# Reordering the loads, squares and evictions of the first three token groups in an encoder kernel

## The diff under test

The first x tiles are requested ahead of the gain vector. One Square on a scalar tile is issued on ScalarE ahead of the first group's squares. Group 1's four squares go before the key projections, and group 2's among group 1's projections; the statistics and first scalings of group 1 are issued before the key projections of group 0. Transposes of tiles 0 to 11, apart from tile 1, are evicted on VectorE. `warm_pe` gets 44 + 4 + 4 + 4 matmuls instead of 24 + 6.

```diff
+        load_x(0)
         k.dma("sp", gvec, gvecs_d[0:1, :].partition_broadcast(128), writes=[gvecB])
-        load_x(0)
...
-            evac(hnT[:, :, tl * 128:(tl + 1) * 128], bb.rearrange("p (a b) -> p a b", a=8), [bankB[bi]], [hnTB[tl]], eng=("act" if n % 2 else "dve"))
+            evac(hnT[:, :, tl * 128:(tl + 1) * 128], bb.rearrange("p (a b) -> p a b", a=8), [bankB[bi]], [hnTB[tl]], eng=("act" if n == 1 or (n > 11 and n % 2) else "dve"))
...
+        k.op("act", lambda: nc.scalar.activation(out=eps_t[:, 1:2], in_=EPS_AP, func=AF.Square), reads=[epsB])
         squares(0)
         rstd(0)
         apply(0)
         apply(1)
-        warm_pe(24)
+        warm_pe(44)
         do_tr(0)
+        warm_pe(4)
         do_tr(1)
+        squares(1)
+        warm_pe(4)
         do_tr(2)
-        warm_pe(6)
+        warm_pe(4)
         do_tr(3)
-        square1(1, 0)
-        square1(1, 1)
...
             if g == 0:
-                proj_k(0)
-                square1(1, 2)
-                proj_k(1)
-                square1(1, 3)
                 rstd(1)
                 apply(4)
                 apply(5)
+                proj_k(0)
+                proj_k(1)
                 proj_v(0)
                 do_tr(4)
                 proj_v(1)
                 do_tr(5)
+                square1(2, 0)
+                square1(2, 1)
                 proj_q()
                 k.dma("pool", wzT, wzT_d.rearrange("(g p) d -> p g d", p=128), reads=[xtB[0][1]], writes=[wzTB])
+                square1(2, 2)
+                square1(2, 3)
                 do_tr(6)
                 do_tr(7)
-                squares(2)
                 rstd(2)
```

## The computation

```python
def rms_norm(x, g):
    xf = x.astype(jnp.float32)
    y = xf * lax.rsqrt(jnp.mean(xf * xf, axis=-1, keepdims=True) + RMS_EPS)
    return (y * g.astype(jnp.float32)).astype(x.dtype)

def even_mixer(h, w_in, w_out, rel_table, lambdas, subln_g, lam_init):
    z = h @ w_in                                                     # (B, S, 2048)
    zf = z[..., :FOURIER_WIDTH]
    ...
    f = fourier_mix(zf)            # real part of a 2-D DFT over positions, channels
    ...
    a = diff_attention(q, k, v, rel_table, lam, lam_init, subln_g)
    return jnp.concatenate([f, a], axis=-1) @ w_out
...
# each layer: h = h + mixer(rms_norm(h)); h = h + swiglu(rms_norm(h)); layer 1 mixes by gating
```

## Baseline

| What | Value |
|---|---|
| Median of three runs | 1981.17 us (1979.89 to 1981.32) |
| The profiled execution: time; span of its slowest core | 1981.21 us; 1979.9 us |
| TensorE busy, share of the span | 93% |
| VectorE, ScalarE, GpSimd busy | 41%, 46%, 8% |
| TensorE's share of the chain that ended last | 80% |
| TensorE busy, 0 to 100 us | 64.67 us of 100 |
| TensorE busy, 100 to 150 us | 47.28 us of 50 |

### Its profile

One profiled execution on the slowest core, in us unless ns is written; L12 is line 12 of the kernel. 1 busy time (PEld: TensorE's weight loads), 2 busy tenths in 40 slices (PEclk: granted clock), 3 DMA queues, 4 the chain that ended last, 5 costly groups with the idle time before them and its releaser, 6 DMA issues.

```text
span 1979.9 us, 35974 instructions; the slowest of 8 cores (1972.6 to 1979.9 us)
## 1 busy us (share of the span) xinstructions
PE 1846.3 (93%) x12563; PEld 999.5 (50%) x12741; DVE 810.9 (41%) x1698; ACT 903.4 (46%) x1225; POOL 149.9 (8%) x176
## 2 busy tenths in 40 slices
PE   5797999999999987799999999899999999999997
PEld 3575555577655654544444444444444444444443
DVE  3583454455555654742222211323645122212145
ACT  3563788888878889612200112145653131011121
POOL 0000000000000000012200111012031211001100
PEclk7899999999999999999999999999999999999999
DMA  9324122000324001358830563233033886036512
GB/s 235 112 65 79 52 57 47 24 2 7 104 62 154 14 24 29 55 76 110 114 54 11 64 86 43 43 48 60 12 43 43 106 118 86 1 43 85 76 69 103
DMA packets 137054, 129.49 MB, mean 65 GB/s; under 512 B 9777, under 2 KB 116529, under 8 KB 136882
## 3 DMA queue, kind: packets, MB, share of 16 engines
q0 software_dynamic: 112544, 69.22, 26.6%
q1 hardware_dynamic: 24338, 57.96, 9.2%
HBM read 187.97 MB, written 8.39 MB: 99 GB/s over the span
## 4 chain that ended last, share of the span: by engine, by line
PE 80%; ACT 7%; issue 6%; DVE 5%; DMA 2%; DVEq 0%; ACTq 0%; SPq 0%
PE psum L1254 15%; PE psum L1256 15%; PE psum L1277 15%; PE psum L1023 9%; PE psum L982 5%; PE psum L1416 3%; PE psum L1408 3%; PE psum L871 2%; ACT arena L1006 2%; PE psum L787 2%; ACT arena L1004 2%; PE psum L1361 2%; ACT arena L1009 1%; PE psum L727 1%; PE psum L800 1%
## 5 line engine op out<-in xcount | busy, mean ns | idle before, releaser
L1254 PE MATMUL psum<-arena 128*128 128x512 bf16 x1378 | 330.8, 380 | 1.8 <-issue 0.2
L1260 ACT ACTIVATE arena<-psum 128x512 f32<-128x512 f32 x176 | 104.9, 597 | 498.5 <-PE psum L1254 485.3
L1256 PE MATMUL psum<-arena 128*128 128x512 bf16 x1382 | 329.9, 379 | 1.4
L1023 PE MATMUL psum<-arena 128*128 128x129 bf16 x4096 | 316.5, 222 | 4.9 <-DVE arena L1010 3.2
L1277 PE MATMUL psum<-arena 128*128 128x512 bf16 x1378 | 307.0, 381 | 1.7 <-issue 0.2
L1023 PEld LDWEIGHTS psum<-arena 128*128 128x128 bf16 x4096 | 250.8, 98 | 114.1 <-issue 79.2
L1261 DVE TENSOR_TENSOR arena<-psum,arena 128x512 bf16<-128x512 f32 x176 | 121.3, 691 | 453.7 <-PE psum L1256 439.1
L1004 ACT ACTIVATE arena<-psum 128x1024 bf16<-128x1024 f32 x244 | 243.4, 1024 | 63.7 <-PE psum L983 56.5
L982 PE MATMUL psum<-arena 64*128 64x512 bf16 x512 | 175.6, 383 | 49.5 <-ACT arena L1006 21.1
L1256 PEld LDWEIGHTS psum<-arena 128*128 128x128 bf16 x1408 | 137.7, 98 | 166.2
L1254 PEld LDWEIGHTS psum<-arena 128*128 128x128 bf16 x1408 | 137.9, 98 | 165.8 <-issue 1.4
(11 more groups left out here) (122 smaller groups left out, 1612.9 us busy)
## 6 DMA issues: line engine op xcount, KB each, us to landing
arena<-w POOLq DMA_DIRECT2D x88, 512.0 KB, 8.2
arena<-x SPq DMA_DIRECT2D x48, 512.0 KB, 7.3
arena<-w POOLq DMA_DIRECT2D x44, 256.0 KB, 9.8
arena<-dft SPq DMA_DIRECT2D x8, 1024.0 KB, 6.3
out<-arena SPq DMA_DIRECT2D x16, 512.0 KB, 2.7
arena<-wown SPq DMA_DIRECT2D x8, 576.0 KB, 4.4
arena<-wfo SPq DMA_DIRECT2D x8, 512.0 KB, 7.8
arena<-w_uv POOLq DMA_DIRECT2D x4, 1024.0 KB, 15.3
```

The costliest lines, as they stand in the source:

```text
L1023: return lambda: nc.tensor.matmul(psum[:, c0:c0 + 129], lhsT=P_[:, idx * 128:(idx + 1) * 128], rhs=Vp[h // 2][:, kt, h % 2, 0:129], start= ...
L1254: k.group("pe", [(lambda kk=kk: nc.tensor.matmul(bank(b1), lhsT=w13[sl][:, 0, kk, jj * 128:(jj + 1) * 128], rhs=hnT_[:, kk, ts], start=(kk ...
L1256: k.group("pe", [(lambda kk=kk: nc.tensor.matmul(bank(b3), lhsT=w13[sl][:, 1, kk, jj * 128:(jj + 1) * 128], rhs=hnT_[:, kk, ts], start=(kk ...
```

## Measured

Change in run time: -0.52%.

The changed kernel takes 1971.57 us (median of six runs) against 1981.14 us before (six runs): 0.9948 times as long, 95% interval 0.9934 to 0.9963. Two of the six runs, above 2080 us, fell into a disturbed state and are left out of the ratio; the other four took 1969.19 to 1972.24 us. The profiled execution took 1970.89 us, and its slowest core, now core 0, spans 1969.6 us.

What follows compares the result with a forecast made beforehand. The prediction took the start of each group's statistics chain to pace the opening, with TensorE the limit afterwards. Group 2's 13 us less about 1 us for group 3 gave 1981.2 - 12 = 1969 us, range 1963 to 1976.

Steps and rivals of the forecast that it cites:

- The chain that paces the opening: Opening, no engine full: the start of each group's statistics sets the pace; for groups 1 and 2 the squares release it.
- Group 0, 1.5 us from an earlier x and an early table load: First token group: loading the table early and requesting x ahead of the gain vector brings it forward by about 1.5 us.
- Group 1, about 8 us: Second token group: squares no longer alternate with key evictions, so statistics start near 27 us instead of 34.81.
- Group 2, 13 us: Third token group: four squares move among group 1's projections, hiding most of some 5 us; 13 us gained by 53.94.
- Group 3, whose x was to come late: Fourth token group: with DMA engines 88% busy its x cannot come much earlier; this takes back about 1 us of 13.
- Evictions on VectorE: Five transposes' evictions moved to VectorE, at most 1.01 us each, lengthen its chain; named within the path to slower.
- Fillers may raise the clock sooner: Opening on TensorE: filler matmuls run in its waits and may raise its clock sooner; no size given.
- The path to slower: Opening: late x for groups 2 and 3, squares holding back evictions, longer VectorE chain: 1986 us; chance of slower 0.04.

## Afterwards

### Why the prediction was right, and where it was off

**The main cause of the gain is the new order of squares and statistics on ScalarE and VectorE; the evictions on VectorE, measured together with the filler matmuls, are the second.** The kernel went from 1981.14 to 1971.57 us (ratio 0.9948). With the old order of squares and statistics put back alone the ratio was 0.9975, and attention, which starts 10.8 us sooner with the whole change (mean over the cores), started only 5.1 us sooner. With the old evictions and filler matmuls put back the ratio was 0.9970 and attention 3.2 us later than with the whole change (with the fillers alone put back, 0.9951 and 1.3 us). With the old start put back, x requested behind the gain vector and no early table load, the ratio was 0.9940 and attention 0.6 us sooner. The intervals of 0.9975 and 0.9970 overlap; the mean span of the cores over the runs behind these ratios separates them better: 1970.4 us with the old order and 1968.7 with the old evictions and fillers, against 1965.3 with the whole change. The losses at attention add up to 5.7 + 3.2 - 0.6 = 8.3 of 10.8 us; the other 2.5 us are no single part's and were not followed further.

**The forecast, 1969 us from a sum of 12 us, held: the medians differ by 9.6 us, and the ratio makes it 10.3. That it came so near is partly luck, since two terms were off in opposite directions.** The sum was 13 us for group 2 less 1 us for group 3. Step by step:

- *The chain that paces the opening* was named rightly: squares, then a group's statistics, scaling and transposes, with TensorE waiting. And as forecast, the later stages, which TensorE fills, kept the gain: 10.8 us at the start of attention, 10.5 us in the mean span of the cores.
- *Group 0, 1.5 us from an earlier x and an early table load*: its statistics did start 1.8 us sooner, but that was worth nothing at the end. With the old start, statistics of groups 0 and 1 were 1.6 us later and those of group 2 not at all. The gain was spent waiting for weights, which did not land sooner.
- *Group 1, about 8 us*: measured 8.0 us (34.7 to 26.7 us, means). Its squares no longer stand behind key evictions, as argued.
- *Group 2, 13 us*: this is the term that was mis-sized; it measured 8.2 us (53.7 to 45.5). The prediction asked whether x of group 2 would be there, and it was. It did not ask whether the weights would be. The query projection now came up before its weights had landed at about 39.8 us, and two squares of group 2 and two transposes stood behind it. With that projection issued behind them the statistics started at 41.6 us, 12.1 us sooner than before: nearly the 13 forecast.
- *Group 3, whose x was to come late and "take back about 1 us of 13"*: this step named the wrong wait. The statistics of group 3 gained 9.7 us, more than group 2's 8.2, and x did not hold them: its last square had ended 2.1 us before them (mean; 6.5 us before the change). They stand on VectorE behind the copy of the transposes of group 2's third tile, and that behind group 1's projections on TensorE. With the query projection moved behind group 2, group 3 gained 11.3 us, no more, since group 1's projections still came behind that projection. So the landing of weights, and not of x, kept the opening somewhat below the sum.
- *Evictions on VectorE* were counted only as a risk of up to 1.01 us each. They were a gain: on ScalarE the copy of group 1's last transposes stands behind squares that wait for the query weights, and the statistics of group 3 start 3.6 us later (both evictions and fillers put back; with the fillers alone put back, not at all). The risk was there too: group 2's last copy, on VectorE, stands behind the statistics of group 3, and TensorE waits 5.4 us for it instead of 2.1 with the old evictions and fillers.
- *Fillers may raise the clock sooner*: they do, from 0.58 granted between 20 and 30 us with the old fillers to 0.80 with the new (means of the cores), but this was worth nothing up to group 3's statistics and 1.3 us at attention, which the times do not resolve (ratio 0.9951 without the new fillers, 0.9948 with them).

The path to slower, x of groups 2 and 3 too late while early squares hold back evictions, did not come about, but its two halves were seen: squares that hold back an eviction when it is left on ScalarE, and weights, not x, that are late.

### What to carry to other kernels

When work in an opening is pulled forward, write down beside every wait that is removed which load is the next to be waited for, weights as well as inputs, and when it lands; the gain ends there. Where one engine works through a line in order, put what waits for a transfer behind what does not: moving one projection behind two squares and two tiles' transposes that were ready took 3.9 us out of a group's wait (1.6 us of it reached the next group, whose work still stood behind that projection), and moving a copy to an engine without such a wait was worth more than the earlier first request. Where transfers already fill the DMA engines, as here, requesting one sooner can only make another later.

### What the runs showed of the hardware

- Requesting the key weights sooner did not land them sooner. On core 0 they were requested at 10.99 us before and at 7.76 us after; the x request that waits for their landing went out at 23.24 us before and at 26.44 us after (means over the cores: requested at 10.4 and 8.4, x request at 23.4 and 25.3). With the old start alone put back they were requested at 10.7 us and that x request went out at 23.5. In between, the DMA share was full in both (above 1.0 from 10 to 30 us, mean over the cores).
- TensorE's clock fell in some cores and not in others at the same place of the same kernel. After 4.31 us of idle on core 0, sixteen key matmuls took 6.05 us, the first eight 3.57 us with a granted clock of 0.50; on core 6, after 1.42 us of idle, the same sixteen took 3.61 us. When a weight load lands late it can thus cost twice: the wait, and a slower start behind it.
- The dip of the granted clock that stood at 80 to 90 us before (0.62, mean of the cores) stands at 60 to 70 us after (0.74). After, it follows a wait that the change itself made: TensorE idles 5.4 us before the key projections of group 2 (1.5 us before the change), while VectorE does group 3's statistics and scaling ahead of the copy they need. Eight matmuls behind it then take 3.57 us; with the old evictions and fillers put back, after 2.06 us of idle on core 2, the same eight took 1.89 us.
